# Three projections of a streaming encoder in column groups: 64 rows in two groups per step, the last 16 rows in four groups for eight steps at once, and the ring of weight buffers at eight places earlier

## The chip, the cores and the metric

The program runs on all 8 cores of one Trainium2 chip. Each core has its own engines: TensorE (PE for its matmuls, PEld for its weight loads), VectorE (DVE), ScalarE (ACT), GpSimd (POOL), SyncE (SP, which only issues transfers here), and 16 DMA engines. The metric is the time of one execution on the slowest core, in microseconds (us). Before the change it is 412.02 us, the median of three runs (411.74 to 412.14).

## The reference

One layer of an encoder for 512 prompt frames and 64 sample frames, model width 1024, all in float32:

```python
proj = h @ w_in                      # q,k,v | z | gates | b_x, b_gate | c_q, c_f, c_i, c_g
qkv, a_conv_new = causal_dwconv(a_qkv, a_conv_prev, a_conv_w); qkv = silu(qkv)
o_a, a_s_new = gated_delta_rule(l2norm(q) * DK_A**-0.5, l2norm(k), v, g, beta, a_s)
o_a = rmsnorm(o_a, a_norm) * silu(a_z)
y_b = rg_lru(...) * gelu(b_gate)
o_c, c_s_new = hgrn2_recurrence(silu(c_q), 1 - forget, c_i, log(forget), c_s)
o_c = rmsnorm(o_c, c_norm) * silu(c_g)
x = x + concat([o_a, y_b, o_c]) @ w_out
x = x + cross_attention(rmsnorm(x), rmsnorm(mem) @ w_k, rmsnorm(mem) @ w_v)
x = x + conv_ffn(rmsnorm(x)); y = rmsnorm(x)
```

The states (the last three rows before the convolution among them) are outputs too.

## The kernel before, in words

**Who computes what.** Every core runs the recurrences over its whole sequence of L = 512 frames in four tiles of 128, and everything that is needed only for its own frames (q, z, the gates of the output, attention, feed-forward) for its own window at the end: N = 80 rows for the projections, W = 76 behind them.

**Weights.** They come as "slots" of 128 x 1024 elements (512 KB), numbered in order of use, loaded by SP in that order, one after the other in one queue; before each load SP waits until the buffer's last user has released it. Slots up to c_i and the projections of the own window sit in four buffers `raw`. Slots of `w_k` and `w_v` (the memory's keys and values, numbers 29 to 44) sit in a ring of eight (`MEM_RING`): four in the room of `XL`, given up when c_i is done, and the four of `raw`. From `w_out` on there is a ring of all 27 places.

**TensorE's work** is one list, made by `schedule()` ahead of the run; every engine walks the same list and does its share of each item, so the list fixes the order on each engine. Between about 110 and 250 us it is woven from two things. *Tasks* are pieces of the recurrences: for the gated delta rule the inverses of two halves (`inv`, phases T1, X1, ... T6, Y6, 32x32 or 64x64 matmuls on `t_tmp` and `t_LT`), and for each tile c the phases rows, ks, vnew and o, written R, S, V and O here (so S2 is `ks` of tile 2); for HGRN2 `hg` with v, kd, kdt and o per tile, and for the own tile 3 a ladder of levels: a0, b1, a1, b2, a2, ... where DVE forms two differences of `t_cbT` in `t_hE` (lines 1715, 1716), ACT takes their exp, POOL multiplies `t_hK` (line 2358), DVE multiplies into `t_xbT` (1745) and copies the last result (1723, 1725), and PE multiplies `t_xbT` by `t_hK`. *Fill* is the list of projections, one "k step" (128 of the 1024 inputs) at a time: q, bg_cq (gate and c_q together), z, each 8 k steps of 512 columns, c_g with 8 k steps of 256, then `w_k` and `w_v`, whose weights are split by ACT (`t_WH`, high part) and POOL (`t_WL`, low part, line 2211) three slots ahead. `schedule()` keeps a reckoned time with a cost for each k step (`STEP_COST`, 0.86 where none stands) and puts a task as soon as it is reckoned ready, else the next item of fill.

**The projections of q, bg_cq and z** take the activations `XO` (128 x 80) as the stationary operand and the weights (128 x 512) as the moving one: one float32 matmul of 80 x 512 per k step, two records in the profile. The result lies as 80 rows of 512. ACT copies it to `rows_q` or `rows_m` (`t_NS`), PE turns it (`turn`), DVE or ACT takes it on. For q the turn is a matmul with `turn_q`, which adds the three stored convolution rows as well; DVE then runs the four taps of the convolution straight from PSUM (`tap`, line 1405). The later projections (w_out, w_q, w_o, up, down) already work in column groups: per k step two matmuls of 64 rows x 256 columns, and per slot or group of four slots ("rest") four matmuls of 32 rows x 128 columns for each k step.

**Two places where PE stands behind others.** The first part of `w_k` uses the bank of c_g, so it waits for ACT's copy of c_g's rows to `t_NS`, which in ACT's list stands behind four `t_WH` pieces and the exp of level 2. The sum of squares of q (`l2`, item 4) uses bank 2 and waits for DVE's copy of c_g's turned rows (`t_cgT`, line 1371).

## Time and profile before

| what | value |
| --- | --- |
| median of 3 runs | 412.02 us |
| the profiled execution, own time | 412.77 us |
| its span on the slowest core (core 2) | 410.7 us; the eight cores 406.5 to 410.7 |
| PE busy | 381.1 us, 93% of the span, granted clock 1.00 in nearly all slices |
| DVE, ACT, POOL busy | 210.8 (51%), 176.5 (43%), 131.8 (32%) us |
| chain that ended last, by engine | PE 73%, DVE 12%, POOL 5%, ACT 3%, issue 3%, DMA 2% |
| PE idle, longest single waits | 8.3 us at the start for the activations, then none above 1.9 us |

How to read it: PE is the busiest engine by far, so a wait of another engine costs time only where PE stands idle for it. "Busy" of PE runs from the start of a matmul to its modelled end; matmuls overlap, so what a piece of work really takes is the distance from its start to the start of the next piece. The chain of waits is followed backwards from the last instruction.

### The profile page before, as it was taken

The numbers are of one execution on the slowest core, as the hardware profiler recorded it, in microseconds if no ns is written. First come the engines' busy times: TensorE is split into PE (matmuls) and PEld (weight loads), VectorE is DVE, ScalarE is ACT, GpSimd is POOL, SyncE is SP. The second block draws the span as 40 slices with busy tenths as digits, with TensorE's granted clock in tenths as the row PEclk, the third lists the DMA queues.
The fourth block names the chain that finished last, engine by engine and source line by source line (L and its number), as shares of the span: only waits on it lengthen the run. The fifth ranks groups of instructions, "written<-read, shape, count | busy, mean of one in ns | idle before, by whom it ended". The sixth has DMA issues, their size and how long they took to land.

```text
span 410.7 us, 10818 instructions; the slowest of 8 cores (406.5 to 410.7 us)
## 1 busy us (share of the span) xinstructions
PE 381.1 (93%) x4578; PEld 281.2 (68%) x4578; DVE 210.8 (51%) x537; ACT 176.5 (43%) x362; POOL 131.8 (32%) x152
## 2 busy tenths in 40 slices
PE   1999999989988899999899989999999999999994
PEld 1957687768864567666688778676766677677663
DVE  0197889975888428756375321212321665566101
ACT  2573687688682752384824444052113110111011
POOL 1065567885431340018565967100000000000000
PEclk9999999999999999999999999999999999999998
DMA  7987622105001332359441999799999999999201
GB/s 200 300 274 224 238 96 101 53 9 168 32 2 61 101 106 103 104 162 334 172 153 51 306 332 346 233 328 303 329 342 333 318 310 343 337 327 315 108 3 38
DMA packets 23995, 82.08 MB, mean 200 GB/s; under 512 B 3270, under 2 KB 4326, under 8 KB 23820
## 3 DMA queue, kind: packets, MB, share of 16 engines
q1 hardware_dynamic: 22950, 78.56, 58.7%
q0 software_dynamic: 784, 2.82, 1.8%
q8 instruction: 36, 0.59, 0.6%
q14 instruction: 11, 0.09, 0.1%
q10 hardware_dynamic: 214, 0.03, 0.0%
HBM read 78.50 MB, written 2.89 MB: 198 GB/s over the span
## 4 chain that ended last, share of the span: by engine, by line
PE 73%; DVE 12%; POOL 5%; ACT 3%; issue 3%; DMA 2%; ACTq 0%; SPq 0%; DVEq 0%; POOLq 0%
PE pg L829 57%; PE pm L829 11%; DMA t_kvT<-in_x_dram 2%; POOL t_WL L2211 2%; PE pg L938 2%; POOL t_lev L2222 1%; DVE t_XL L1298 1%; PE pm L1121 1%; DVE pg L1346 1%; ACT t_tmp L1805 1%; DVE t_past L1285 1%; DVE t_hE L1715 1%; DVE t_hE L1716 1%; DVE t_past L1287 1%; POOL t_lev L2267 1%
## 5 line engine op out<-in xcount | busy, mean ns | idle before, releaser
L2211 POOL TENSOR_TENSOR t_WL<-t_raw,t_WH 128x512 fp32r<-128x512 f32 (+1 forms) x30 | 55.3, 1859 | 42.3 <-ACT t_WH L1805 42.0
L829 PE MATMUL pg<-t_more_raw,t_xw 128*32 128x128 f32 (+1 forms) x1056 | 62.2, 311 | 0.0
L829 PEld LDWEIGHTS pg<-t_more_raw,t_xw 128*32 128x32 f32 (+1 forms) x1056 | 42.4, 119 | 15.8 <-issue 5.2
L829 PE MATMUL pg<-t_XH,t_WH 128*128 128x512 f32 (+1 forms) x120 | 49.5, 413 | 2.3 <-POOL t_WL L2211 1.4
L829 PE MATMUL pg<-t_WH,t_XH 128*128 128x512 f32 x128 | 45.1, 412 | 4.3 <-DVE t_Kn L1315 1.9
L829 PE MATMUL pg<-t_XL,t_WH 128*128 128x512 f32 (+1 forms) x120 | 46.8, 390 | 0.0
L829 PE MATMUL pg<-t_XH,t_WL 128*128 128x512 f32 x112 | 43.7, 390 | 0.0
L2372 POOL TENSOR_TENSOR t_yrow<-t_x_pk,t_w_final 128x384 f32<-128x384 f32 x1 | 1.0, 1000 | 130.6 <-ACT t_yrow L1805 130.6
L1805 ACT ACT_TABLE_LOAD x27 | 34.6, 1283 | 1.7 <-PEq L2499 1.3
L829 PEld LDWEIGHTS pg<-t_WH,t_XH 128*128 128x128 f32 x128 | 24.0, 188 | 11.2 <-issue 4.8
L829 PEld LDWEIGHTS pg<-t_XH,t_WH 128*128 128x128 f32 (+1 forms) x120 | 21.8, 182 | 10.5 <-DVE t_XL L1298 2.9
L829 PE MATMUL pg<-t_raw,t_XO 128*80 128x512 f32 (+1 forms) x64 | 28.5, 544 | 0.0
L1805 ACT ACTIVATE t_WH<-t_raw 128x512 fp32r<-128x512 f32 (+2 forms) x31 | 24.2, 809 | 7.8 <-PE pg L829 7.7
L1805 ACT ACTIVATE t_ug<-t_ug 128x148 f32<-128x148 f32 x11 | 3.6, 327 | 54.2 <-DVE t_ug L1389 54.2
L829 PE MATMUL pg<-t_more_raw,t_F 128*32 128x128 f32 (+1 forms) x456 | 26.7, 310 | 0.0
L829 PEld LDWEIGHTS pg<-t_XL,t_WH 128*128 128x128 f32 (+1 forms) x120 | 21.8, 181 | 5.3 <-issue 1.0
L829 PE MATMUL pg<-t_WL,t_XH 128*128 128x512 f32 x64 | 25.1, 392 | 0.0
L829 PEld LDWEIGHTS pg<-t_XH,t_WL 128*128 128x128 f32 x112 | 21.0, 188 | 4.5
L829 PEld LDWEIGHTS pg<-t_more_raw,t_F 128*32 128x32 f32 (+1 forms) x456 | 18.4, 119 | 7.6 <-issue 2.9
L1414 DVE TENSOR_TENSOR t_x_pk<-pg,t_x_pk 128x384 f32<-128x384 f32 x6 | 3.3, 558 | 37.6 <-PE pg L829 37.6
L2211 POOL TENSOR_TENSOR t_WL<-t_more_raw,t_WH 128x512 fp32r<-128x512 f32 x16 | 20.4, 1296 | 4.9 <-ACT t_WH L1805 4.9
L1805 ACT ACTIVATE t_yrow<-t_x_pk 128x256 f32<-128x256 f32 (+2 forms) x8 | 3.5, 437 | 34.0 <-DVE t_x_pk L1414 34.0
(326 smaller groups left out, 693.9 us busy)
## 6 DMA issues: line engine op xcount, KB each, us to landing
t_more_raw<-in_weights_dram SPq DMA_DIRECT2D x86, 512.0 KB, 15.0
t_raw<-in_weights_dram SPq DMA_DIRECT2D x48, 512.0 KB, 4.7
t_kvT<-in_x_dram SPq DMA_DIRECT2D x4, 512.0 KB, 9.7
t_tmp<-in_mem_prompt_dram SPq DMA_DIRECT2D x1, 1024.0 KB, 10.1
t_memT<-in_mem_cols_dram SPq DMA_DIRECT2D x1, 1024.0 KB, 12.2
t_Kn<-in_cache_mem_k_dram SPq DMA_DIRECT2D x1, 1024.0 KB, 6.0
t_Vn<-in_cache_mem_v_dram SPq DMA_DIRECT2D x1, 1024.0 KB, 6.5
out_dram<-t_Kn POOLq DMA_DIRECT2D x1, 1024.0 KB, 12.6
```

Of the source, the lines that this page charges most:

```text
L829: return pe.matmul(out, lhsT, rhs, start=start, stop=stop, skip_group_check=within)
L938: q = pe.transpose(turned_to(to, r), rows[:, r, :], ident[:])
L1121: q = pe.transpose(half_of(C, x)[:, h, :], kvT[:, 4 * x + 2 * p + h, tile], ident[:])
L1285: v.tensor_tensor(out[:, 0:PRE - j], out[:, 0:PRE - j], term[:, 0:PRE - j], ALU.add).then_inc(*past_dve.did(x, f"j{j}"))
L1287: v.tensor_tensor(out, st, w, ALU.mult).then_inc(*past_dve.did(x, "j0"))
L1298: v.scalar_tensor_tensor(XL[:, k, :], x_bank(k), col("mix", k), XH[:, k, :].bitcast(F32), ALU.mult, ALU.subtract).then_inc(*feed_dve.did(0 ...
L1346: v.scalar_tensor_tensor(acc if j == 3 else part_sum, pre[:, j:j + L], par[:, wcol[j]:wcol[j] + 1], part_sum, ALU.mult, ALU.add).then_inc( ...
L1715: v.tensor_tensor(E[:, :, :, 0, :], ref, bb[:, :, :, 0, :], ALU.subtract).then_inc(*D_(f"dk{l}"))
L1716: v.tensor_tensor(E[:, :, :, 1, :], bb[:, :, :, 1, :], ref, ALU.subtract).then_inc(*D_(f"dq{l}"))
L1805: return act.activation(out, in_, fn, **kw)
L2211: q = pool.tensor_tensor(low_of(n)[:, m], buffer(n)[:, m], high_of(n)[:, m].bitcast(F32), ALU.subtract)
L2222: return pool.affine_select(out=ap, in_=ap, compare_op=op, fill=fill, base=base, pattern=pattern, channel_multiplier=cm)
```

## The change

Three things change together.

1. q, bg_cq and z ("COL_TILED") no longer run 80 x 512 matmuls. Each k step is two matmuls of 64 rows x 256 columns, which go to partitions 0 to 63 and 64 to 127 of the bank; after the eighth k step a "rest" runs the last 16 rows, four matmuls of 16 x 128 for each of the eight k steps, into the four quarters of columns 256 to 383. A slot is released by the rest, so all four slots of a projection are released at once.
2. What follows takes the new layout: ACT copies 128 x 384 instead of 80 x 512; PE turns with two 128x128 transposes and one matmul of 64 columns; DVE copies the turned parts with four copies (two of 2x64, two of 2x16). For q there is a new copy to `pre_m` ahead of the taps, the taps read `pre_m`, and the three stored rows are added as in k and v (`state`); `turn_q`, its three POOL instructions and its load are gone; the three last rows of q go out by four stores from ACT's queue instead of one.
3. The eight-place ring begins with slot 19 (bg_cq) instead of 29, and `schedule()` reckons 0.45 for a k step of the three and 1.9 for a rest. So the whole weave behind the first q step comes out anew.

```diff
+COL_TILED = ("q", "bg_cq", "z")
+O_TOP, O_REST = 64, N - 64
-FIRST_MEM = FIRST_SLOT[G_OF[("w_k", 0)]]
+FIRST_MEM = FIRST_SLOT[G_OF[("bg_cq", 0)]]
-STEP_COST = {"w_k": 1.4, "w_v": 1.4, "c_g": 0.43, "c_i": 0.7}
+STEP_COST = {"w_k": 1.4, "w_v": 1.4, "c_g": 0.43, "c_i": 0.7, "q": 0.45, "bg_cq": 0.45, "z": 0.45}
-            if kind in LATE:
+            if kind in LATE + COL_TILED:
-            now += STEP_COST.get(OUTS[fill[f][1]][0], 0.86) if fill[f][0] == "part" else 0
+            now += STEP_COST.get(OUTS[fill[f][1]][0], 0.86) if fill[f][0] == "part" else 1.9 if fill[f][0] == "rest" else 0
...
+                elif kind in COL_TILED:
+                    w = by_k(buffer(n), kind)[:, k, :]
+                    for h in range(2):
+                        mm(bank(BANK[g])[O_TOP * h:O_TOP * h + O_TOP, 0:PACK_A], XO[:, kk, 0:O_TOP], w[:, PACK_A * h:PACK_A * h + PACK_A], begins, ends)
+                    return
...
+                        cols_, many = (slice(O_TOP, N), O_REST) if kind in COL_TILED else (slice(TOP, WP), REST)
                         for j in range(B32):
-                            q = mm(bank(BANK[g])[q32(j), PART[1]], x_[:, TOP:WP], w[:, P * j:P * j + P], False,
+                            q = mm(bank(BANK[g])[32 * j:32 * j + many, PART[1]], x_[:, cols_], w[:, P * j:P * j + P], False,
...
+                if kind in COL_TILED:
+                    rows = rows_q if kind == "q" else rows_m
+                    for t in range(2):
+                        pe.transpose(to[:, t * P:t * P + P], rows[:, t * P:t * P + P], ident[:])
+                    mm(to[:, 256:256 + 4 * O_REST], rows[:, 256:384], heads(ident[:])[:, :, 0:O_REST]).then_inc(*turn_pe.did(g, "t"))
+                    return
...
-                    v.tensor_copy(cqT[:, :, FROM:P], pre[:, 2:4, 0:N])
-                    v.tensor_copy(gateT[:], pre[:, 0:2, 0:N]).then_inc(*post_dve.did(g, "evac"))
+                    for x, to in enumerate((gateT, cqT[:, :, FROM:P])):
+                        lo, hi = turned_parts(g, slice(2 * x, 2 * x + 2))
+                        v.tensor_copy(to[:, :, 0:O_TOP], lo)
+                        q = v.tensor_copy(to[:, :, O_TOP:N], hi)
+                    q.then_inc(*post_dve.did(g, "evac"))
...
-                pre = heads(turn_bank(g))
+                pre = pre_m[:, 0, 0:HEADS * N].rearrange("p (h i) -> p h i", i=N)
+                if j == 0:
+                    for x in range(2):
+                        two = slice(2 * x, 2 * x + 2)
+                        lo, hi = turned_parts(g, two)
+                        v.tensor_copy(pre[:, two, 0:O_TOP], lo)
+                        q = v.tensor_copy(pre[:, two, O_TOP:N], hi)
+                    q.then_inc(*tap_dve.did(0, "pre"))
...
+                    v.tensor_tensor(o, o, past[:, 0, :, 0:HEADS].rearrange("p t h -> p h t"), ALU.add).then_inc(*tap_dve.did(0, "state"))
...
+                if kind in COL_TILED:
+                    f(to[:, 0:384], bank(BANK[g])[:, 0:384], ACT.Copy).then_inc(*rows_act.did(g, "rows"))
+                    if kind == "q":
+                        act.wait_ge(*rows_act.at(g, "rows"))
+                        for j in range(4):
+                            at = 32 * j + O_REST
+                            act.dma_start(a_conv_out[:, P * j:P * j + P], rows_q[at - PRE:at, 256:384]).then_inc(stored, 16)
+                    return
```

How the order comes out anew, at three places.

TensorE, from the last step of c_i on. `t_XO` rows are k steps of q; `t_tmp` rows are phases of the inverses (pm the first half, pg the second); `t_cvT`, `t_hK` and `t_kdt` are v, kdt and o of HGRN2's first tile. Before:

```order
L829 MATMUL pg<-t_raw,t_XO 80x512
L829 MATMUL pm<-t_tmp 32x32 x32
L1166 MATMUL pm<-t_ident,t_cvT 128x128 x2
L829 MATMUL pg<-t_raw,t_XO 80x512
L829 MATMUL pm<-t_tmp 32x32 x32
L829 MATMUL pg<-t_raw,t_XO 80x512
L829 MATMUL pg<-t_tmp 32x32 x32
L829 MATMUL pg<-t_raw,t_XO 80x512
L829 MATMUL pm<-t_tmp 32x32 x32
L1187 MATMUL pm<-t_ident,t_hK 128x128 x2
```

and with the change:

```order
L830 MATMUL pg<-t_raw,t_XO 64x256 x4
L830 MATMUL pm<-t_tmp 32x32 x32
L1172 MATMUL pm<-t_ident,t_cvT 128x128 x2
L830 MATMUL pg<-t_raw,t_XO 64x256 x2
L830 MATMUL pg<-t_tmp 32x32 x32
L830 MATMUL pg<-t_raw,t_XO 64x256 x2
L830 MATMUL pm<-t_tmp 32x32 x32
L830 MATMUL pg<-t_raw,t_XO 64x256 x2
L830 MATMUL pg<-t_tmp 32x32 x32
L1193 MATMUL pm<-t_ident,t_hK 128x128 x2
```

Ahead of the transposes of `t_hK` stood four k steps and now stand five; of the four inverse phases ahead of them one more is of the second half.

GpSimd, around the first slots of `w_k` (slots 29, 30, 31, two `t_WL` pieces each) and the first three levels of HGRN2's own tile (`t_hK` with 128x128, 64x2, 32x4). Before:

```order
L2358 TENSOR_TENSOR t_hK<-t_ckT,t_hE 128x128
L2211 TENSOR_TENSOR t_WL<-t_more_raw,t_WH 128x512 x4
L2358 TENSOR_TENSOR t_hK<-t_ckT,t_hE 128x64x2
L2211 TENSOR_TENSOR t_WL<-t_more_raw,t_WH 128x512 x2
L2358 TENSOR_TENSOR t_hK<-t_ckT,t_hE 128x32x4
```

and with the change:

```order
L2248 TENSOR_TENSOR t_WL<-t_more_raw,t_WH 128x512 x2
L2392 TENSOR_TENSOR t_hK<-t_ckT,t_hE 128x128
L2248 TENSOR_TENSOR t_WL<-t_more_raw,t_WH 128x512 x2
L2248 TENSOR_TENSOR t_WL<-t_raw,t_WH 128x512 x2
L2392 TENSOR_TENSOR t_hK<-t_ckT,t_hE 128x64x2
L2248 TENSOR_TENSOR t_WL<-t_raw,t_WH 128x512 x2
L2392 TENSOR_TENSOR t_hK<-t_ckT,t_hE 128x32x4
```

Slot 29 is split ahead of the first level, and slot 31 ahead of the second.

VectorE, in the same stretch. `t_tmp<-pm,t_gv,t_tmp` is the DVE part of S, `t_xbT`, `t_hE` are levels, `t_zT` and `t_cgT` the turned z and c_g. Before:

```order
L1672 SCALAR_TENSOR_TENSOR t_tmp<-pm,t_gv,t_tmp 128x128 x4
L1733 COPY t_xbT<-t_cqT 64x2x128 x2
L1715 TENSOR_TENSOR t_hE<-t_cbT 128x128
L1716 TENSOR_TENSOR t_hE<-t_cbT 128x128
L1515 TENSOR_TENSOR t_SQ<-t_gateT,t_zT 128x2x76
L1745 TENSOR_TENSOR t_xbT<-t_cqT,t_hE 64x2x64 x2
...
L1716 TENSOR_TENSOR t_hE<-t_cbT 128x32x4
L1745 TENSOR_TENSOR t_xbT<-t_cqT,t_hE 64x2x16x4 x2
L1723 COPY_PREDICATED t_xbT<-t_lev,pm 128x512
L1371 COPY t_zT<-pg 128x320
L1371 COPY t_cgT<-pg 128x160
```

and with the change:

```order
L1713 SCALAR_TENSOR_TENSOR t_Sa<-t_Sa,t_gv,pm 128x128 x4
L1704 SCALAR_TENSOR_TENSOR t_tmp<-pm,t_gv,t_tmp 128x128 x4
L1777 TENSOR_TENSOR t_xbT<-t_cqT,t_hE 64x2x64 x2
...
L1748 TENSOR_TENSOR t_hE<-t_cbT 128x32x4
L1380 COPY t_zT<-pg 128x2x64
L1381 COPY t_zT<-pg 128x2x16
L1380 COPY t_zT<-pg 128x2x64
L1381 COPY t_zT<-pg 128x2x16
L1384 COPY t_cgT<-pg 128x160
L1777 TENSOR_TENSOR t_xbT<-t_cqT,t_hE 64x2x16x4 x2
```

The part of S2 now stands right ahead of level 1 (`t_xbT`, 64x2x64), and the copies of z and c_g ahead of level 3 instead of behind it.

## Rows read from the trace of the kernel before

**Rows 1.** One stretch: length; busy PE, PEld, DVE, ACT, POOL; clock, DMA share, GB/s.

```profile
135.09:188.80 53.71, 53.05 (x940) 35.57 (x940) 31.34 (x94) 29.51 (x71) 12.79 (x14) 1.00 0.40 127
```

**Rows 2.** Waits of PE over the whole span: releaser, us in total, times, longest.

```profile
PE pg L829 <- DVE t_Vn L1315: 2.3, 2, 1.5
```

**Rows 3.** PE in order of time: start, us to the modelled end, what, [idle before].

```profile
127.71 1.02 PE L829 MATMUL pg<-t_raw,t_XO 128*80 128x512 f32 x2
128.66 0.75 PE L829 MATMUL pm<-t_tmp 32*32 32x32 f32 x64
...
133.97 0.98 PE L829 MATMUL pm<-t_tmp 32*32 32x32 f32 x64 [1.84 <-DVE t_tmp L1633]
135.09 0.44 PE L1187 MATMUL pm<-t_ident,t_hK 128*128 128x128 f32 x2
...
178.63 1.02 PE L829 MATMUL pg<-t_raw,t_XO 128*80 128x512 f32 x2
179.49 0.38 PE L1166 MATMUL pm<-t_ident,t_cvT 128*128 128x128 f32 x2
...
180.56 1.05 PE L829 MATMUL pm<-t_tmp,t_LT 128*128 128x128 f32 x8
...
189.73 0.50 PE L829 MATMUL pg<-t_WH,t_XH 128*128 128x512 f32 x1 [0.93 <-ACT t_NS L1805]
...
196.41 1.10 PE L829 MATMUL pg<-t_rows_q,t_ones 128*128 128x512 f32 x2 [1.19 <-DVE t_cgT L1371]
```

**Rows 4.** PE in order of time, one group of slots of the projection "up".

```profile
331.02 3.67 PE L829 MATMUL pg<-t_raw,t_xw 128*64 128x256 f32 x32
334.63 0.55 PE L938 MATMUL pg<-t_ident,t_rows_f 128*128 128x128 f32 x3
335.11 1.95 PE L829 MATMUL pg<-t_raw,t_xw 128*32 128x128 f32 x64
336.99 3.67 PE L829 MATMUL pg<-t_more_raw,t_xw 128*64 128x256 f32 x32
```

**Rows 5.** DVE in order of time, from the scans to the levels.

```profile
130.88 2.63 DVE L1582 TENSOR_TENSOR_SCAN t_cbT<-t_ones,t_cbT 128x128 f32<-128x128 f32 x8
...
155.15 0.89 DVE L1405 TENSOR_SCALAR t_qT<-pg,t_par 128x76 f32<-128x76 f32 x4
...
184.30 1.30 DVE L1715 TENSOR_TENSOR t_hE<-t_cbT 128x128 f32<-128x128 f32 x1
185.53 1.35 DVE L1716 TENSOR_TENSOR t_hE<-t_cbT 128x128 f32<-128x128 f32 x1
...
196.19 0.28 DVE L1715 TENSOR_TENSOR t_hE<-t_cbT 128x128 f32<-128x128 f32 x1
```

**Rows 6.** POOL in order of time, first slots of w_k.

```profile
184.19 2.54 POOL L2211 TENSOR_TENSOR t_WL<-t_more_raw,t_WH 128x512 fp32r<-128x512 f32 x2 [0.94 <-ACT t_WH L1805]
190.40 0.52 POOL L2358 TENSOR_TENSOR t_hK<-t_ckT,t_hE 128x128 f32<-128x128 f32 x1
```

**Rows 7.** ACT and its queue in order of time.

```profile
177.33 1.28 ACT L1805 ACT_TABLE_LOAD   x1
...
183.48 1.15 ACT L1805 ACTIVATE t_WH<-t_more_raw 128x512 fp32r<-128x512 f32 x2 [0.33 <-DMA t_more_raw<-in_weights_dram]
186.91 0.42 ACT L1805 ACTIVATE t_hE<-t_hE 128x256 f32<-128x256 f32 x1 [1.81 <-DVE t_hE L1716]
187.24 2.17 ACT L1805 ACTIVATE t_WH<-t_more_raw 128x512 fp32r<-128x512 f32 x4
189.31 0.36 ACT L1805 ACTIVATE t_NS<-pg 80x256 f32<-80x256 f32 x1
...
256.66 1.01 ACTq L2157 DMA_DIRECT2D out_dram<-t_st_rows  x3
```

**Rows 8.** DVE in order of time, end of the first half of w_v.

```profile
242.25 1.22 DVE L1760 SCALAR_TENSOR_TENSOR t_Sc<-t_Sc,t_small,pm 64x64 f32<-64x64 f32 x4 [9.34 <-ACT t_hE L1805]
243.50 1.41 DVE L1315 SCALAR_TENSOR_TENSOR t_Vn<-pg,t_mstat,t_Vn 128x512 f32<-128x512 f32 x2
```

More of the change, by code:

```diff
@@ L141 @@
 OWNER = {_i: _x for _x in HOME for _i in HOME[_x]}
-FIRST_MEM = FIRST_SLOT[G_OF[("w_k", 0)]]
+FIRST_MEM = FIRST_SLOT[G_OF[("bg_cq", 0)]]
 MEM_RING = HOME["XL"] + [(FIRST_MEM + _i) % RAW for _i in range(RAW)]
-LATE_RING = HOME["memT"] + HOME["cvT"] + HOME["kvT"] + HOME["LT"] + MEM_RING + HOME["W"] + HOME["XH"]
-assert (FIRST_LATE - FIRST_MEM) % len(MEM_RING) == 0 and len(LATE_RING) == RAW + MORE_RAW
+MEM_NEXT = [MEM_RING[(FIRST_LATE - FIRST_MEM + _i) % len(MEM_RING)] for _i in range(len(MEM_RING))]
+LATE_RING = HOME["memT"] + HOME["cvT"] + HOME["kvT"] + HOME["LT"] + MEM_NEXT + HOME["W"] + HOME["XH"]
+assert len(LATE_RING) == RAW + MORE_RAW
 BUFFER, USED_BEFORE, _last_use = {}, {}, {}
@@ L668, in build @@
         past_dve = Steps(sem("past_dve"), [(x, ["j0", "m1", "j1", "m2", "j2"]) for x in "ab"])
-        tap_dve = Steps(sem("tap_dve"), [(0, [f"tap{j}" for j in range(4)])])
+        tap_dve = Steps(sem("tap_dve"), [(0, ["pre", "tap0", "state", "tap1", "tap2", "tap3"])])
         for kind in ("gates", "w_q", "bg_cq", "z", "c_g"):
@@ L763, in build @@
         block = ctx.enter_context(nc.Block())
-        STATES, ALL_STORES = 4, 1 + 5 + 1 + 2
-        EARLY_CONSTS, ZEROS, CONSTS, STATE_READY, LATE_READY = 7, 12, 51, 16 * 2, 16
+        STATES, ALL_STORES = 4, 4 + 5 + 1 + 2
+        EARLY_CONSTS, ZEROS, CONSTS, STATE_READY, LATE_READY = 7, 12, 48, 16 * 2, 16
         @block.sync
@@ L923, in turn @@
                 pe.wait_ge(*rows_act.at(g, "rows"))
-                if kind == "q":
-                    pe.wait_ge(own_loaded, 16 * 2)
-                    pe.wait_ge(const_ready, CONSTS)
                 if kind == "bg_cq":
@@ L940, in turn @@
                     return
+                if kind in COL_TILED:
[4 more added lines that the diff above has]
+                    return
                 for j in range(COLS[kind] // P):
                     c = slice(j * P, (j + 1) * P)
-                    if kind == "q":
-                        q = mm(to[:, j * P:j * P + N], rows_q[0:N + PRE, c], turn_q[0:N + PRE, :])
-                    elif kind in ("z", "c_g"):
-                        at = (j + (HEADS if kind == "c_g" else 0)) * N
+                    if kind == "c_g":
+                        at = (j + HEADS) * N
                         q = pe.transpose(to[:, at:at + N], rows_m[0:N, c], ident[0:N, 0:N])
-                    else:
-                        q = pe.transpose(to[:, j * P:j * P + N], rows_m[0:N, c], ident[0:N, 0:N])
                 q.then_inc(*turn_pe.did(g, "t"))
@@ L1362, in turned @@
                     v.wait_ge(const_ready, CONSTS)
-                    v.tensor_copy(cqT[:, :, FROM:P], pre[:, 2:4, 0:N])
-                    v.tensor_copy(gateT[:], pre[:, 0:2, 0:N]).then_inc(*post_dve.did(g, "evac"))
-                elif kind in ("z", "c_g"):
-                    at, to = (0, zT) if kind == "z" else (HEADS * N, cgT)
-                    if kind == "z":
-                        v.wait_ge(*rgy_dve.at(0, "y"))
-                    v.wait_ge(*turn_pe.at(G_OF[("c_g", 0)], "t"))
-                    v.tensor_copy(to[:], turn_bank(g)[:, at:at + to.shape[1] * N].rearrange("p (h i) -> p h i", i=N)).then_inc(*post_dve.did(g, "evac"))
+                    for x, to in enumerate((gateT, cqT[:, :, FROM:P])):
[3 more added lines that the diff above has]
+                    q.then_inc(*post_dve.did(g, "evac"))
+                elif kind == "z":
+                    v.wait_ge(*rgy_dve.at(0, "y"))
+                    v.wait_ge(*turn_pe.at(G_OF[("c_g", 0)], "t"))
+                    for x in range(2):
+                        two = slice(2 * x, 2 * x + 2)
+                        lo, hi = turned_parts(g, two)
+                        v.tensor_copy(zT[:, two, 0:O_TOP], lo)
+                        q = v.tensor_copy(zT[:, two, O_TOP:N], hi)
+                    q.then_inc(*post_dve.did(g, "evac"))
+                elif kind == "c_g":
+                    v.tensor_copy(cgT[:], turn_bank(g)[:, HEADS * N:6 * N].rearrange("p (h i) -> p h i", i=N)).then_inc(*post_dve.did(g, "evac"))
                 else:
@@ L1401, in tap @@
                 settle(tap_dve)
-                pre = heads(turn_bank(g))
+                pre = pre_m[:, 0, 0:HEADS * N].rearrange("p (h i) -> p h i", i=N)
+                if j == 0:
+                    for x in range(2):
+                        two = slice(2 * x, 2 * x + 2)
+                        lo, hi = turned_parts(g, two)
+                        v.tensor_copy(pre[:, two, 0:O_TOP], lo)
+                        q = v.tensor_copy(pre[:, two, O_TOP:N], hi)
+                    q.then_inc(*tap_dve.did(0, "pre"))
+                    settle(tap_dve)
                 for b in range(4):
@@ L1866, in rows @@
                 to = rows_q if kind == "q" else rows_m
+                if kind in COL_TILED:
[6 more added lines that the diff above has]
+                    return
                 f(to[0:nt, 0:COLS[kind]], bank(BANK[g])[0:nt, 0:COLS[kind]], ACT.Copy).then_inc(*rows_act.did(g, "rows"))
-                if kind == "q":
-                    act.wait_ge(*rows_act.at(g, "rows"))
-                    act.dma_start(a_conv_out[:, 0:WIDE], rows_q[N - PRE:N, :]).then_inc(stored, 16)
             def post(g):
```

17 lines of the change are left out of this document (10 added, 7 removed).

## The prediction

> **What bounds the kernel now.** I read the shares of busy time first: PE is busy for 93% of the span, so the question at each place is whether PE works or waits. Then the busy time by stretch: from 135.09 to 188.80, where nearly all touched work stands, PE is idle for only 0.66 of 53.71 us [rows 1]. There each microsecond of matmul that goes is worth a microsecond, until something else is late. The list of PE's waits and PE in order of time then show where it does wait: 1.84 before 133.97 for a DVE result, 0.93 before `w_k` for ACT's `t_NS`, 1.19 before the sum of squares of q for DVE's `t_cgT` [rows 3], and 2.3 in two waits for `t_Vn` [rows 2]. Last come DVE, ACT and POOL in order of time, to see what stood behind each wait [rows 5 to 8]. Behind 257 us PE is busy nearly throughout and the weights lie ready, so what is won up to there passes to the end.
>
> **A, matmul work saved.** A k step of 80x512 alone between other jobs takes 0.95 us (127.71 to 128.66), in a run 0.86 (178.63 to 179.49) [rows 3]. I count about 20 lone ones and 4 in runs: 22.4 us for the 24. The new form stands in "up": eight k steps of two 64x256 in 3.61 us (331.02 to 334.63), 0.45 each; the rest for eight k steps 1.88 (335.11 to 336.99) [rows 4]. With the same 0.09 more for a lone one: 24 x 0.45 + 20 x 0.09 + 3 x 1.88 = 18.2 us. The turns of this kind take 0.48 [rows 4] against 0.3 to 0.85 of the old ones; over three they come out even. Saved: 4.2 us.
>
> The 0.09 is what a lone step loses to its change of shape here. The Trainium skill (TensorEngine Tiling (Array Packing), Tiling Modes) says that the array is drained when the tiling mode changes. By that rule each lone new step could lose more than the old one, since the old 128x80 step shared its mode with the 128x128 jobs. Were the loss 0.2 each, A would be 2.0 us; that is one reason for the weight of the small gain below.
>
> **B, what is not kept in the first stretch.** The transposes of `t_hK` at 135.09 stand behind a chain of other engines: DVE ends eight scans at 133.5 [rows 5], PE waits 1.84 on DVE until 133.97 [rows 3], and `t_hK` follows by ACT and POOL. None of it gets shorter. The order puts five k steps ahead of the transposes instead of four: 5 x 0.54 = 2.7 us of work where 4 x 0.95 = 3.8 stood, so 1.1 us becomes idle time of PE. Behind 135.09 remain 18.2 - 2.7 = 15.5 us instead of 22.4 - 3.8 = 18.6: 3.1 of the 4.2 are saved there.
>
> **C, new waits up to the first level.** Everything woven behind q comes closer together on PE, while DVE and ACT have more to do. DVE gets four copies and a state add ahead of the taps: four taps take 0.89 per tap number [rows 5], the copies by the same row's 0.22 per instruction 0.9, the state 0.25; a `t_LT` or inverse copy queued behind them is late by some 0.9 at one place, where PE has little fill left. ACT's queue now issues four stores for q behind its copy: three take 1.01 [rows 7], so four about 1.3 where one stood. The Y phase of an inverse waits on ACT behind them, I take 0.3 lost; two more short phases 0.3 and 0.2. The second half's last inverse phase stands behind two table loads of 1.28 [rows 7] with a silu: 0.65. Together 2.35, and the idle 0.66 of [rows 1] goes: net 1.7 us. Bounds: 0 to 4, the upper if each of the five is paid in full. I take 1.7, since PE has k steps to fill most of such gaps. PE then ends S2's matmuls at about 181.5, as it did (180.56 + about 0.9 [rows 3]): in the new order more of the fill stands ahead of them.
>
> In the taps three of four now read two operands from SBUF instead of one. The Trainium skill (SBUF — State Buffer, SBUF: two separate sides) says that a DVE operation with two SBUF inputs and a GpSimd operation that reads SBUF shut each other out for a whole instruction. By it the 12 new ones could each stand behind a multiplication of POOL; this case's rows agree that such pairs suffer (next part), and the price would be at most one POOL instruction, as 0.52 at 190.40 [rows 6], or 0.5 us, inside C's bounds.
>
> **D, the levels.** This is the step with most in it. DVE's two differences for level 1 (lines 1715, 1716) take 1.30 and 1.35 (184.30 to 186.88) [rows 5], while POOL splits slot 29 from 184.19 to 186.73 in pieces of 1.27 [rows 6]. With POOL idle the same instruction takes 0.28 [rows 5]. POOL was that late because slot 29's data were: ACT waited 0.33 for the transfer until 183.48 [rows 7]. With the ring beginning at slot 19, slot 29 has a place as soon as c_i's neighbour is done, some 20 us earlier, and the order places its two `t_WL` ahead of level 0's `t_hK`; they are over by about 181.3. So from S2's end at 181.5, by the spacing of the same instructions before: DVE's S part to 182.4, L1745 and L1725 by their durations (0.8, 0.7) to 184.0, then the pair at 0.28 each to 184.6 instead of 186.88. ACT's exp 0.42, four `t_WH` 2.17, `t_NS` 0.36 [rows 7] follow to 187.55, and `w_k` begins at 187.6 instead of 189.73 [rows 3]. PE itself gets there at 188.8 - 3.1 + 1.7 = 187.4, so both are level. Gain up to here: 2.1.
>
> Level 2: its `t_hK` now stands behind the pieces of slots 30 and 31. POOL starts them after ACT's exp (0.42) and one `t_WH` (0.54), at 185.6 to 185.7; four at 1.27 end at 190.8, and 0.52 makes 191.3 (before: 190.92). The next pair, with POOL at `t_hK` and then idle, takes 0.55: 191.9. The copies of z and c_g stand directly behind, not behind level 3's two instructions: five at about 0.25 make 193.1. Item 4 starts at 193.2 instead of 196.41. PE arrives then, with the 5.5 us of work between 189.73 and 195.2 [rows 3]. Gain up to here: 3.2.
>
> **E, the end of `w_v`'s first half.** DVE ran four `t_Sc` (1.22) ahead of `t_Vn` at 243.50 [rows 8], and PE waited 1.5 for it [rows 2]. In the new order `t_Vn` stands first; the wait falls to about 1.0. Gain 0.5. Two k steps less of `w_v` stand between the last sum of squares and `w_out`, four instead of six or seven; at the 1.4 us that the list reckons for each they still cover about 4 us of DVE's normalisation: nothing in time, and each us beyond them would cost one.
>
> **The sum.** -2.1 at `w_k`, grown to -3.2 at item 4, -0.5 by E: -3.7. For small waits in the new weave behind 197, where each engine's order changed but the rows of before show none of it, I allow 0.4. The profiled execution would take 412.77 - 3.3 = 409.5; the median of the runs shown stands 0.75 below it: 408.7 us.
>
> **Rivals.**
> 1. *All of it is kept.* C is 0, as PE's list has fill at each of the five places. For it: DVE is busy only 31 and ACT 30 of 53.7 us [rows 1]. Against it: the gate of `w_k` at 187.55 doesn't depend on PE alone, so S2 must end early as well. Then S2 ends near 180.2, the ladder and PE both shift by 1.3 to 1.5: -5.0, 407.0 us. Chance 0.14.
> 2. *Everything is eaten.* The taps and stores cost C's 4, or the pair still meets POOL: S2 ends at 183, the pair (0.55) at 186.2, `w_k` at 189.2, item 4 at 194.9, and 0.7 to 1.5 goes in the new weave. About 412.0, within 0.8 us of before. Chance 0.17 together with its neighbours of 411.2 to 412.8.
> 3. *Slower: level 2 stands behind two slots.* The new POOL order puts `t_hK` behind slots 30 and 31. If slot 29's or 30's pieces still meet level 1's pair, it takes 2.58 again and ends at 186.7; ACT's exp and so slot 30's pieces come at 188, four of 1.27 end at 193.1, `t_hK` 193.6, a pair met by slot 32 another 2.6, 196.2, the copies 197.4: item 4 is 1.0 late. It decides if the pair starts before POOL has done slot 29, that is if POOL's pieces come later than 183. With 0.5 back from E and 1 to 1.5 lost in C's places: 413.5 us. The exclusion in the skill's page on SBUF, named above, is the same mechanism: by it a pair under POOL always pays the whole instruction, and the rows of level 1 agree. For it: the rows show the price twice over. Against it: slot 29 is freed from its data. Chance 0.10.
> 4. *A part.* Gains of 1 to 2 us, with one of the levels caught or A at 2.0: about 410.6. Chance 0.13.
> The forecast, a gain of 2 to 4.3, has the rest, 0.46.
>
> **The numbers.** 0.2%, or 0.8 us, is about what a measurement of this kernel can tell from no change. Faster by more: 0.46 + 0.14 + 0.13 and a small share of rival 2's edge, 0.75. Within: 0.15. Slower: 0.10. The range leaves out half of rival 1 and rival 3: 406.8 to 411.7; the forecast's own is 407.7 to 410.0.
>
> **What would show it.** A: lone k steps at about 0.54, runs at 0.45, rests at 1.9 each. B: the transposes of `t_hK` still near 135.1. C: PE's idle time from there to 181 near 2 us, under inverse phases and `t_LT`. D: both differences of level 1 near 0.28, `w_k` near 187.6, item 4 near 193.2. E: the wait for `t_Vn` near 1.0. The forecast is wrong if level 1's pair still takes 2.6, if POOL gets slot 29 after 183, or if the gain at 197 is not there at 257.

## The result: 3.7% slower, and the profile after

The changed kernel takes 427.34 us (median of four runs, 423.51 to 428.68) against 411.88 us: ratio 1.037, 95% interval 1.034 to 1.040. Forecast were 408.7 us and at most 411.7. The prediction was wrong, in sign and in size. The profiled execution has a span of 425.3 us on core 6 (416.6 to 425.3 over the cores), where 410.7 stood.

The page of the kernel after, busy shares and the two lines of the clock and the transfers (40 slices, digits are tenths):

```profile
PE 389.9 (92%) x4814; PEld 292.3 (69%) x4814; DVE 214.9 (51%) x547; ACT 176.9 (42%) x362; POOL 130.7 (31%) x149
...
PEclk9999999999987975999999899999999999999998
DMA  7995514041004230507634993599999999999001
```

PE is busy for 9 us more, not 4 less, and the clock, before at full speed in nearly all slices, falls in four of the slices 12 to 16 (117 to 170 us) and a little in slice 23. The fall in the first of these, behind a wait of 1.6 us for DVE near 113 us, isn't new: six of the eight cores of the kernel before show 0.83 between 110 and 120 us. PE's waits (releaser, us in total, times, longest), which answer to [rows 2], on core 6, the slowest, as in all lines of this kernel where no other core is named:

```profile
PE pg L830 <- issue: 5.9, 2, 4.1
PE pm L830 <- issue: 3.8, 2, 2.8
PE pg L830 <- DVE t_Kn L1321: 3.4, 2, 2.5
PE pg L830 <- DVE t_Vn L1321: 1.7, 2, 0.9
```

"Issue" is waiting for nothing that the profile shows, 9.7 us of it (1.84 of them turn out to be a wait for DVE at level 4, see the experiments); before it was 0.7. PE in order of time where it happens, beside [rows 3]:

```profile
128.75 0.65 PE L830 MATMUL pg<-t_raw,t_XO 128*64 128x256 f32 x4
129.33 0.75 PE L830 MATMUL pm<-t_tmp 32*32 32x32 f32 x64
134.14 1.12 PE L830 MATMUL pg<-t_raw,t_XO 128*64 128x256 f32 x4 [4.06 <-issue]
...
150.18 0.69 PE L830 MATMUL pm<-t_tmp 32*32 32x32 f32 x45
153.64 0.31 PE L830 MATMUL pm<-t_tmp 32*32 32x32 f32 x3 [2.77 <-issue]
153.88 1.12 PE L830 MATMUL pg<-t_more_raw,t_XO 128*64 128x256 f32 x4
```

The second stall, 2.77 us ahead of 153.64, lies in the middle of a group of equal matmuls that needs nothing new. It stands at the same matmul (three before the group's end) on all eight cores, for 1.8 to 4.1 us; the first, 4.06 us ahead of 134.14 and of q's fifth k step, takes 3.8 to 5.7. Behind each a k step takes 1.05 us (134.14 to 135.19) instead of 0.58. The stretches around them show both levels of the clock (length; PE, PEld, DVE, ACT, POOL; clock, DMA share, GB/s):

```profile
130.00:134.00 4.00, 0.08 (x8) 0.00 (x0) 3.97 (x10) 0.48 (x2) 1.31 (x2) 0.87 0.66 261
134.00:140.00 6.00, 5.86 (x144) 3.89 (x145) 1.15 (x3) 3.10 (x9) 1.99 (x2) 0.52 0.02 5
140.00:147.00 7.00, 6.36 (x239) 4.53 (x238) 2.55 (x8) 2.72 (x8) 2.68 (x3) 1.00 0.12 16
154.00:170.00 16.00, 16.00 (x266) 10.84 (x270) 7.53 (x30) 3.21 (x10) 0.89 (x2) 0.50 0.01 3
```

0.50 is 1.2 GHz. Both times PE had stood still for microseconds before. On the other cores the second low stretch is shorter: their clock is 0.57 to 1.00 between 154 and 170 us. And SP's issues show what was in flight (start, us that the issues took together):

```profile
124.53 2.93 SPq L815 DMA_DIRECT2D t_more_raw<-in_weights_dram  x4
143.97 2.85 SPq L815 DMA_DIRECT2D t_raw<-in_weights_dram  x4
```

Four slots, 2 MB, went out together when c_i, and again when q's rest, gave up four buffers at once. The queues of kind "instruction" in two stretches of the DMA view (queue, packets, MB, share of 16 engines), the first 127 to 131.5, the second 131.5 to 134.2:

```profile
q1 hardware_dynamic: 453, 1.66, 95.7%
q14 instruction: 1, 0.01, 0.4%
...
q1 hardware_dynamic: 116, 0.41, 38.1%
q8 instruction: 1, 0.02, 2.1%
```

The 16 KB packet of q8 started at 131.63 us, with 0.35 of the four slots' 2 MB still to come, and was through at 132.53; PE went on at 134.14. That q8 carries PE's code is inferred, but the traces bear it out by counts. These lines of the two pages, before and then after, stand beside 4578 and 4814 matmul records of PE, each with its weight load:

```profile
q8 instruction: 36, 0.59, 0.6%
```

```profile
q8 instruction: 38, 0.62, 0.6%
```

That is one packet for about 127 records. And counted from the start of the list, both stalls above stand at such a distance: behind record 970 and behind record 1477, which are 507 records, or about four packets, apart.

Where the time went, by places of the program, medians of the eight cores' profiles (us; the places are the first k step of q, the first transposes of `t_hK`, the first matmul of `w_k`, the sum of squares of q, the first of `w_out`):

| kernel | q to t_hK | to w_k | to item 4 | to w_out | to the end | span |
| --- | --- | --- | --- | --- | --- | --- |
| before | 9.29 | 54.50 | 6.69 | 61.47 | 152.70 | 408.40 |
| after | 12.32 | 60.07 | 5.31 | 66.15 | 152.71 | 420.80 |
| ring alone | 10.78 | 54.73 | 6.69 | 61.47 | 152.69 | 409.90 |
| one in flight | 10.64 | 55.26 | 5.31 | 66.89 | 152.85 | 414.75 |
| two in flight | 10.64 | 56.15 | 5.29 | 66.12 | 152.72 | 414.70 |
| old ring | 10.64 | 71.02 | 5.30 | 65.97 | 152.71 | 429.00 |
| spaced | 10.64 | 57.97 | 5.30 | 66.04 | 152.78 | 417.20 |
| spaced, old order | 9.20 | 59.21 | 5.60 | 61.77 | 152.73 | 411.15 |
| spaced, short low halves | 10.63 | 57.68 | 5.29 | 60.99 | 152.74 | 410.80 |
| before, short low halves | 9.30 | 54.43 | 5.32 | 61.19 | 152.68 | 406.30 |
| even, old order | 9.20 | 57.01 | 6.40 | 62.11 | 152.80 | 410.85 |
| even, old order, filled wait | 9.21 | 57.05 | 5.93 | 61.56 | 152.72 | 409.70 |
| even, new order, memory's norm later | 9.29 | 56.24 | 5.33 | 66.05 | 152.80 | 412.40 |

So there are three losses (3.0, 5.6 and 4.7 us) and one gain (1.4). "Spaced" and "even" are two ways to spread the loads, told with the experiments. The time is that of the slowest core, and the stalls differ from core to core, so it grows by more than the median core: after, the slowest is 4.5 us above it, before 2.3.

### The profile page after: what moved, and what is told of

It is laid out like the page before. It is cut to its first block, busy times and chain, and to the rows that moved or that the text cites. A ratio compares the mean times of both kernels' runs of the same rounds, so it can differ in the third digit from the quotient of the medians.

```text
span 425.3 us, 11296 instructions; the slowest of 8 cores (416.6 to 425.3 us)
## 1 busy us (share of the span) xinstructions
PE 389.9 (92%) x4814; PEld 292.3 (69%) x4814; DVE 214.9 (51%) x547; ACT 176.9 (42%) x362; POOL 130.7 (31%) x149
## 4 chain that ended last, share of the span: by engine, by line
PE 76%; DVE 9%; issue 5%; POOL 4%; ACT 4%; DMA 1%; ACTq 0%; DVEq 0%; POOLq 0%
PE pg L830 59%; PE pm L830 12%; PE pg L942 1%; POOL t_lev L2259 1%; DMA t_kvT<-in_x_dram 1%; POOL t_WL L2248 1%; PE pm L1127 1%; DVE t_XL L1304 1%; ACT t_tmp L1837 1%; DVE pg L1352 1%; ACT L1837 1%; DVE t_past L1291 1%; PE pm L1051 1%; DVE t_past L1293 1%; POOL t_lev L2301 1%
## 5 line engine op out<-in xcount | busy, mean ns | idle before, releaser
L2248 POOL TENSOR_TENSOR t_WL<-t_raw,t_WH 128x512 fp32r<-128x512 f32 (+1 forms) x30 | 54.2, 1822 | 37.0 <-ACT t_WH L1837 36.8
L830 PE MATMUL pg<-t_more_raw,t_xw 128*32 128x128 f32 (+1 forms) x984 | 58.7, 311 | 0.0
L830 PEld LDWEIGHTS pg<-t_more_raw,t_xw 128*32 128x32 f32 (+1 forms) x984 | 39.6, 119 | 14.4 <-issue 4.6
L830 PE MATMUL pg<-t_more_raw,t_F 128*32 128x128 f32 (+1 forms) x504 | 29.3, 310 | 0.0
L830 PEld LDWEIGHTS pg<-t_more_raw,t_F 128*32 128x32 f32 (+1 forms) x504 | 20.4, 119 | 8.1 <-issue 2.9
L830 PEld LDWEIGHTS pg<-t_XH,t_WL 128*128 128x128 f32 x112 | 21.3, 190 | 4.7
L1837 ACT ACTIVATE t_tmp<-pm 128x256 f32<-128x256 f32 (+2 forms) x24 | 10.6, 454 | 19.8 <-PE pm L830 17.7
L830 PE MATMUL pg<-t_raw,t_XO 128*16 128x128 f32 (+1 forms) x192 | 14.6, 326 | 4.1 <-issue 4.1
```

The lines of the kernel that those rows point to most:

```text
L830: return pe.matmul(out, lhsT, rhs, start=start, stop=stop, skip_group_check=within)
L1837: return act.activation(out, in_, fn, **kw)
L2248: q = pool.tensor_tensor(low_of(n)[:, m], buffer(n)[:, m], high_of(n)[:, m].bitcast(F32), ALU.subtract)
```

## Experiments

Theory I: TensorE's code comes late, because loads that were issued together stand ahead of it and because more small matmuls eat more of it; the low clock follows the idle time. Theory A: in the new order DVE's instructions meet POOL's, and both wait for each other. The rivals are in the expectations.

**Ring alone.** The ring's edit of the diff in the kernel before.

> Only the ring moves: the projections are those of before, the eight places begin at slot 19. Theory I (code starves behind bursts): in the changed kernel TensorE stands still at one and the same instruction on every core, around 130 to 134 and 150 to 154 us, while four slots that were issued together land, and the packets that carry instructions come late; the low clock follows from these stalls. Here slots 19 to 22 are again issued together, so one stall is still possible at about 130 us, but less code runs there (a k step is one wide matmul instead of two narrow ones and there is no rest), and slots 23 on are released one by one: at most one stall, 411 to 417 us. Theory II (the narrow matmuls themselves pull the clock down): no stall and no low clock, 410 to 412.5 us.

Measured: 414.61 us, ratio 1.0054 (1.0030 to 1.0078). Nearly all of it lies ahead of `t_hK` (10.78 for 9.29). On six of the eight cores a stall of 0.85 to 3.07 us stands seven records into a group of 64, which is behind record 969 of the list; on core 2:

```profile
130.09 0.26 PE L830 MATMUL pm<-t_tmp 32*32 32x32 f32 x7 [1.84 <-DVE t_tmp L1634]
132.56 0.69 PE L830 MATMUL pm<-t_tmp 32*32 32x32 f32 x57 [2.21 <-issue]
```

Four loads together hold up PE with the old matmuls too. The stall that theory I asks for is there, and the clock is below 1.00 between 130 and 140 us on seven cores, before on four, without any narrow matmul; theory II isn't needed for either.

**One and two loads in flight; the old ring.** In the changed kernel's SP list, ahead of the load of slot n, for slots 20 to 36 (`landed(n - 2)` in the second); the third kernel sets FIRST_MEM back.

```diff
+                if 20 <= n <= 36:
+                    sp.wait_ge(*landed(n - 1))
```

> The changed kernel, but slots 20 to 36 are each issued only when the slot ahead has landed. Theory I: the waits of TensorE for nothing that the profile shows fall from 7.9 us to under 2, the clock stays at 2.4 GHz between 134 and 170 us, and the time falls to 408 to 412 us. Theory II (narrow matmuls pull the clock down, bursts of transfers have nothing to do with it): the granted clock stays at half in 154 to 170 us and the time at 422 us or more.

> As the kernel with one transfer in flight, but two may be. Theory I: what an instruction packet waits for is what is queued ahead of it, 1 MB at some 400 GB/s or about 2.6 us instead of up to 5.2; the stalls shrink to less than half of the changed kernel's, 409 to 416 us. Theory II: as the changed kernel, 422 us or more.

> The new projections and the new order, but the ring of eight begins at slot 29 as before. Each rest then releases four buffers at once, and the next projection's slots are issued only then. TensorE waits for the first slot of bg_cq, z and c_g, about 2 to 3 us each by the 1.3 us per slot at 400 GB/s and 2 us of latency, and bursts of four remain. Theory I: these data waits, and stalls for code within the bursts, 420 to 435 us. Theory II: data waits alone on top of the changed kernel's low clock, 430 us or more.

Measured: 418.85 us (1.0154, 1.0100 to 1.0208), 424.17 (1.0259, 1.0191 to 1.0327) and 432.68 (1.0486, 1.0447 to 1.0524). One in flight takes back 8.5 us: the stall near 150 us is gone or under 0.7, no stretch of 16 us at half clock is left. The time is not down to the 408 to 412 that I gave for theory I, nor at theory II's 422. The stall ahead of the fifth k step stays, 1.6 to 3.2 us. Two in flight falls between, outside my 409 to 416: the stall ahead of the fifth k step takes 1.9 to 4.3 us. Its median core is as fast as with one (414.70 against 414.75), and only its slowest cores make the difference. The old ring shows 1.3 to 1.9 us of this stall with no weight transfer under way; there code is late by itself. It also waits for the first slot of bg_cq (2.4 to 4.3 us), z (0.7 to 3.1) and, on five cores, c_g (up to 2.0), where I had expected 2 to 3 each. Its time fits both theories.

**Loads tied to PE's steps, and two tests of the weave.** Each k step of the three projections counts up a semaphore; slot 19 waits for the fifth, slots 20 to 31 for later ones. The second kernel drops the new entries of STEP_COST and the 1.9 for a rest; the third, and the kernel before in the fourth, also shorten POOL's work on `w_k` and `w_v`:

```diff
+                if OUTS[SLOTS[n][0]][0] in ("w_k", "w_v"):
+                    m = slice(m.start, m.start + 16)
```

> The changed kernel, but the loads of slots 19 to 31 are tied to TensorE's own progress: slot 19 is issued after the fifth k step of q, the next ones one or two k steps apart. No transfer is in flight ahead of the place at 130 us where TensorE stood still, and never more than one or two behind it. Theory I (code is late because of the transfers in flight and because the new stretch eats more code): the stall ahead of the fifth k step falls to the 1.3 us it had with the old ring, where nothing was in flight; later ones are under 0.7; the clock falls only once; 415 to 418 us. Theory II (transfers don't matter, the 418.85 us of one in flight came from something else): at or over 419.

> The same spacing, but the list is reckoned as before (0.86 for a k step of q, bg_cq and z, nothing for a rest), so the weave keeps nearly the old neighbours: four k steps ahead of the first turn of t_hK, level 1 and level 4 beside the old jobs. Theory A (the new weave puts DVE's level instructions under POOL's t_WL pieces, where they take 1.7 to 2.6 us instead of 0.6, and t_Kn behind them): the 1.84 wait ahead of a level and the 2.5 wait for t_Kn go, from the sum of squares of q to w_out it takes 61.5 us as before instead of 66 to 68, and the time is 409 to 413 us. Theory B (the loss is that of code and clock alone): as the spaced kernel within 1 us.

> The spaced kernel, but POOL computes only 16 of each 512 columns of t_WL for w_k and w_v (that part of the low halves is left out, all waits stay). Theory A (DVE and POOL shut each other out): every level instruction of DVE takes 0.3 or 0.6 us, the waits of 1.84 and 2.5 go, and the sum of squares of q to w_out takes 60 to 61.5 us; the time falls by 5 to 8 us against the spaced kernel. Theory B: POOL's work there hides behind TensorE, under 2 us are gained.

> The kernel before, with the same part of t_WL left out. It tells what DVE and POOL cost each other there. Theory A: the pair of level 1 falls from 2.6 us to 0.6 and a little is gained, 1.5 to 3.5 us, much less than in the spaced kernel, because the old order kept most level instructions clear of t_WL. Theory B: no difference between this gain and the spaced kernel's.

Measured: 421.17 us (1.0218, 1.0181 to 1.0255), 418.26 (1.0149, 1.0105 to 1.0193), 416.47 (1.0147, 1.0074 to 1.0219) and 410.10 (0.9968, 0.9948 to 0.9988). In the spaced kernel PE still stands for 1.6 to 1.9 us ahead of the fifth k step, with nothing in flight. And the spacing was a poor one: it starts late and lets loads bunch behind q's end, stalls of 0.8 to 2.5 us (of 0.6 to 2.7 in the old order) stood near 146 us, and it missed its 415 to 418: by the time alone, at or over 419, theory II would hold. What speaks against it is the stall ahead of the fifth k step, 1.6 to 1.9 us here and 3.8 to 5.7 with four loads in flight. The old order missed its 409 to 413, and the third kernel gained 4.7 us on the spaced one where I gave 5 to 8. But the stretch from item 4 to `w_out` is clear: 66.0 us in the new order, 61.8 in the old, 61.0 in the new without most of POOL's work. DVE and POOL of the kernel after:

```profile
229.34 2.59 DVE L1777 TENSOR_TENSOR t_xbT<-t_cqT,t_hE 64x128 f32<-64x128 f32 x2
...
237.76 1.71 DVE L1777 TENSOR_TENSOR t_xbT<-t_cqT,t_hE 64x128 f32<-64x128 f32 x2
```

```profile
229.25 2.53 POOL L2248 TENSOR_TENSOR t_WL<-t_more_raw,t_WH 128x512 fp32r<-128x512 f32 x2
...
238.04 2.56 POOL L2248 TENSOR_TENSOR t_WL<-t_more_raw,t_WH 128x512 fp32r<-128x512 f32 x2 [3.70 <-ACT t_WH L1837]
```

The pair takes 0.60 us with POOL idle (before, 225.59 us). At 229.34 it costs PE a wait of 1.84 (shown as issue, alike on all cores), at 237.76 it delays `t_Kn` behind it, for which PE waits 2.50 where it waited 0.94. Between 225 and 260 us the granted clock is 0.90 to 0.95 on all eight cores, where the kernel before has 1.00. Without most of POOL's work (the third kernel, core 2) the same pair reads:

```profile
229.28 0.65 DVE L1782 TENSOR_TENSOR t_xbT<-t_cqT,t_hE 64x128 f32<-64x128 f32 x2
```

Theory A holds, theory B doesn't. The Trainium skill (SBUF — State Buffer, SBUF: two separate sides) states that a DVE instruction with two SBUF inputs and a GpSimd one that reads SBUF shut each other out for a whole instruction; the trace agrees, 2.59 us being two pieces of 1.27 and little more. In the kernel before, the same work costs 1.4 us at item 4 and hardly anything elsewhere.

**Even loads, a filled wait, more code alone.** The first kernel is the spaced one in the old order with another spacing: slot n (19 to 30) waits for k step 2(n - 18), as the loads went before. The second, on it, and the fourth, on the kernel before, have matmuls that nobody reads ahead of the inverse phase T4 (eleven, and six small ones); the third is the kernel before with each k step as two matmuls of 256 columns.

```diff
+        SCHED.insert(SCHED.index(("inv", 0, "T4")), ("warm", 11))
```

> New projections, the list reckoned as before, and the loads of slots 19 to 30 one behind every second k step, which is how they went out before the change. Theory I (bursts and closely set loads hold up TensorE's code): the unlabelled stall near 146 us that most cores of the spaced kernel in the old order had (1.7 to 2.6 us) is gone or under 1; what stays is the 3.2 us wait for DVE near 130 with the half clock behind it: 411 to 414 us. Theory C (the extra matmuls alone, 384 small ones and 48 more in the k steps, outrun the code supply, whatever the loads do): the stall stays, 416 to 419 us.

> The same with eleven 128x128 matmuls of the identity into columns of q's bank that nobody reads, ahead of the inverse phase T4, where TensorE otherwise stands idle for 3.2 us. They take about 2.4 us and so lie inside the wait. Theory K (the half clock of 134 to 140 us follows from that idle time, and costs some 3 us): granted clock 1.00 in 130 to 140 on all cores and 2 to 4 us less than without them. Theory L (the clock falls for another reason, as the narrow matmuls): no change, or 0 to 1 us slower.

> The kernel before with each k step of q, bg_cq and z as two matmuls of 80 rows x 256 columns instead of one of 512: the same columns of work and the same order, ring and loads, but twice the matmul instructions in these 24 steps, as many as the new form has without its rests. Theory C (code supply): a stall of 0.5 to 1.5 us that no engine or transfer explains shows up between 126 and 150 us, 0.5 to 3 us slower than before. Theory D (code supply suffers from transfers alone): within 0.5 us of before apart from some 0.05 us a step for the second weight load.

> The kernel before with six 128x32 matmuls of the identity into partitions of q's bank that nobody reads, ahead of T4, where it waits 1.84 us for DVE. Two of four cores looked at had a lower clock there in the profile of before. Theory K: no core has a low clock in 130 to 140, and the time falls by 0 to 2 us (the slowest core counts). Theory L: no change.

Measured: 414.43 us (1.0047, 1.0029 to 1.0066), 414.07 (1.0049, 1.0024 to 1.0074), 412.39 (1.0005, 0.9988 to 1.0021) and 411.59 (0.9981, 0.9970 to 0.9993). The even loads take away 3.8 us more and miss my 411 to 414 by little; one core of eight still has a stall above 1 us. The wait for DVE at T4 is 3.25 us, and the clock 0.50 to 0.83 in 130 to 140 on every core. With the wait filled it is 1.00 there on six of eight. Core 2 of both, PE around T4:

```profile
128.60 0.76 PE L834 MATMUL pm<-t_tmp 32*32 32x32 f32 x64 [3.25 <-DVE t_tmp L1670]
...
132.40 2.08 PE L834 MATMUL pm<-t_wr_bd,t_kdt 128*128 128x128 f32 x8
```

```profile
128.24 2.72 PE L835 MATMUL pg<-t_ident 128*128 128x128 f32 x22 [0.81 <-issue]
130.89 0.75 PE L835 MATMUL pm<-t_tmp 32*32 32x32 f32 x64
```

So the clock follows idle time and not narrow matmuls (theory K), though not each time: in the kernel before, four of the eight cores keep 1.00 between 130 and 140 us behind the same wait of 1.84 us. My gain of 2 to 4 us did not come: stalls for code (0.4 to 1.7 us at two or three places of each core) stood in its way. The first, 0.81 us on core 2, lies behind record 970, where the wait for DVE had hidden it. Twice the matmul instructions in the 24 old steps cost no time that can be measured, as theory D has it; but the stall of theory C is there, 0.4 to 1.1 us on five of the eight cores, at the place where the kernel before has 0.65 on two. So extra code alone makes stalls more frequent, and as long as loads are single they cost little. That the stalls are code is shown by where they stand. The kernel before on core 2, and with the filled wait, which adds 12 records to PE's list, on core 0:

```profile
137.06 0.49 PE L829 MATMUL pm<-t_wr_bd,t_kdt 128*128 128x128 f32 x2
138.20 0.83 PE L829 MATMUL pm<-t_wr_bd,t_kdt 128*128 128x128 f32 x6 [0.65 <-issue]
```

```profile
133.60 0.67 PE L830 MATMUL pm<-t_tmp 32*32 32x32 f32 x54
135.07 0.28 PE L830 MATMUL pm<-t_tmp 32*32 32x32 f32 x10 [0.80 <-issue]
```

The stall stood after the second record of the group behind these 64; now it stands after the 54th, 12 records earlier in the program. Counted from the start of the list it hasn't moved: both times it stands behind record 1096. So it is in all sixteen profiles: every stall over 0.4 us labelled issue between 110 and 260 us, on any core, stands within a record of 842, 970, 1096, 1223, 1350, 1477, 1603 or 1730, which are 126 to 128 apart, and PE goes on 0.9 to 1.6 us behind the end of a packet of q8. The one exception is the 1.84 us of level 4 in the new order, which ends with DVE's pair. The queue's count follows too: 36 packets for 4578 to 4600 records, 37 for 4626, 38 for 4814 and 4836.

**The memory's norm behind the scans, and a second filled wait.** The first on the changed kernel with even loads: `mem` 0 to 3 and their `mem_split` behind the k part of HGRN2's first tile. The second adds five 128x128 matmuls ahead of T1 to the kernel before with the filled wait.

> New projections and new order, loads of slots 19 to 30 one behind every second k step, and the first four pieces of the memory's norm (ACT's t_memT and t_XH, POOL's t_XH) moved behind the k part of HGRN2's first tile, where in the kernel before they ran. Theory A (DVE's eight scans take 4.07 us instead of 2.63 because POOL's t_XH and t_tmp stand beside them): the scans take 2.6 to 3 us, and from the first k step of q to the transposes of t_hK it takes 9.2 to 9.5 us instead of the 10.64 of every kernel in the new order. Theory M (the 10.64 come from the code stall of 1.3 to 1.9 us ahead of the fifth k step): the scans may be short, the 10.64 stay. The time 413 to 417 us in either.

> The kernel before with the six small matmuls ahead of T4 and five 128x128 ones of the identity into a free bank ahead of T1, where TensorE waits 1.64 us for DVE on every core and seven of eight cores had the lower clock in 110 to 120. Theory K (idle time brings the clock down, work inside the wait keeps it up): granted clock 1.00 in 110 to 120 on all cores, and 0.5 to 2 us less than before, more than the 0.19% of the one place. Theory L: no more than that.

Measured: 418.17 us (1.0141, 1.0109 to 1.0174) and 412.44 (1.0008, 0.9983 to 1.0033). The eight scans, after (core 2) and in this kernel (core 0):

```profile
127.14 4.07 DVE L1614 TENSOR_TENSOR_SCAN t_cbT<-t_ones,t_cbT 128x128 f32<-128x128 f32 x8
```

```profile
126.97 2.63 DVE L1624 TENSOR_TENSOR_SCAN t_cbT<-t_ones,t_cbT 128x128 f32<-128x128 f32 x8
```

q to `t_hK` falls from 10.64 to 9.29 us, though the stall ahead of the fifth k step (1.9 to 2.1) is still there: theory A, not M. That stall alone hides behind DVE's chain as long as it is short. The time missed my 413 to 417 by 1 us: stalls of 0.8 to 1.8 us stand behind records 1223 and 1350 on six cores. In the second kernel no core has a low clock in 110 to 120, where six of eight had 0.83, and yet it is no faster: the stall still stands behind record 1096, which is 22 records earlier in the program, as many as were added, and lasts 0.6 to 2.1 us on all eight cores. It missed its gain; theory K holds for the clock and not for the time.

## Why the prediction was wrong, step by step

The step that failed most is C: it counted only waits for engines, and the stalls for code with the low clock behind them stood in no term. Keeping one load in flight takes back 6.0 us of them on the median core and 8.5 of the kernel's time. After it come the "small waits behind 197" of the sum, taken at 0.4 us and measured at 4.7, A, which kept 1.2 of 4.2 us, and B, which missed 1.4.

**A, matmul work saved: wrong by nearly three quarters.** The term failed on the price of a lone k step. Before and after, each behind the same 8 matmuls:

```profile
163.60 1.06 PE L829 MATMUL pm<-t_wr_bd,t_kdt 128*128 128x128 f32 x8
164.50 1.02 PE L829 MATMUL pg<-t_raw,t_XO 128*80 128x512 f32 x2
165.45 0.75 PE L829 MATMUL pg<-t_tmp 32*32 32x32 f32 x64
```

```profile
176.29 1.06 PE L830 MATMUL pm<-t_wr_bd,t_kdt 128*128 128x128 f32 x8
177.27 0.65 PE L830 MATMUL pg<-t_raw,t_XO 128*64 128x256 f32 x4
177.86 0.69 PE L830 MATMUL pg<-t_tmp,t_LT 32*32 32x32 f32 x32
```

The step takes 0.59, and the job ahead of it 0.98 instead of 0.90: 0.67 in all, where 0.54 was taken. A lone step loses 0.22 to two changes of shape, against 0.45 in a run. The rule of the Trainium skill (TensorEngine Tiling (Array Packing), Tiling Modes) is that a change of mode drains the array; the trace agrees, with 0.22 us lost where the old step lost 0.09. The 2.0 us that 0.2 a step would leave of A was the better value. The rest's 1.9 was right (1.87, or 1.96 with the 0.09 by which the job ahead of it grows). By these numbers 20 x 0.67 + 4 x 0.5 + 3 x 1.96 = 21.3 us stand against the 22.4 of before. Measured: in the even kernel with the filled wait, core 2, 131.82 to 178.63 less 2.27 of idle time is 44.5 us; the same jobs before, 135.09 to 181.46 less 0.65, 45.7 [rows 3]. 1.2 us over 18 of the 24 steps and two rests.

**B, the chain ahead of `t_hK`: "none of it gets shorter" was right, that it gets no longer was wrong.** The new order puts POOL's `t_XH` beside DVE's scans: 4.07 instead of 2.63 [rows 5], and `t_hK` 1.35 us later (10.64 for 9.29). The other 1.7 us of the 12.32 are the longer stall for code. The forecast followed jobs and not their neighbours on POOL.

**C, new waits: the term (1.7 net, at most 4) missed the mechanism.** None of its five places matters: between `t_hK` and S2 no wait for ACT or DVE is above 0.45 us on any core. Its bounds were built from waits for engines; code and clock stood in no term. The row that warned is the 0.65 of issue in the middle of equal matmuls, ahead of 138.20 in the kernel before (shown with the experiments), which the term took off as idle time that goes. The ring was read as a mere help for slot 29. That a rest frees four buffers together was told in the change and priced only for places, not for what four loads together displace. Code and the clock behind it cost about 8.5 us of the time (one load in flight against the kernel after; 6.0 on the median core), and more stays.

**D, the levels: right in itself.** The differences of level 1 take 0.29 each (197.69, 197.90); POOL was done with slot 29 ahead of them; `w_k` to item 4 takes 5.31 us, forecast 5.6, before 6.69. The gain of 1.4 us is real, and equals what taking away POOL's work gives the kernel before there. But the same collision came up again at level 4 and ahead of `t_Kn`, and costs 4.7 us: the 0.4 for "small waits behind 197" is the term that failed.

**E: right.** The wait for `t_Vn` is 0.94 for 1.48.

**The rivals.** Rival 3 named the right mechanism, DVE's pair under POOL, at the wrong level and with a fifth of the price. No rival had code or clock in it.

What stays open: how the 2 to 3 us by which the best column-grouped kernels still lose (414.1 to 414.4) divide between code stalls, the clock and the gate of `w_k`. Gates take part in it: in those two kernels PE waits 0.5 to 2.2 us for ACT's `t_NS`, where it waited 0.5 to 0.9 before. No version with the column groups beat the kernel before; the kernel before with its wait at T4 filled did, by 0.19% (interval 0.07 to 0.30), and with a second wait filled too it did not.

## What to carry to other kernels

Where PE runs many small matmuls, count its instructions and what is in flight with them: buffers that are given up together are reloaded together, so spread their loads over PE's steps even when the data would be wanted late. A stall labelled issue in the middle of equal matmuls, at the same matmul on each core that has it, is a warning in the profile of before and belongs into the forecast with its worst case. Here its places can be counted out ahead: one every 127 matmul records. When an order is made anew, compare for each DVE instruction with two SBUF inputs and each scan what POOL runs beside it; one collision under a gate costs more than a projection's faster matmuls bring.
